# The feed-forward loop over chunks of a decoder layer, written out in straight-line code

## The edit

The loop is replaced by a Python loop that writes each of the 11 chunks out as instructions of its own, on all four engines. Counts of waits, addresses of loads and buffer numbers, worked out in registers before, become constants; the second argument of the helpers (the chunk number that picks buffers) goes, and the order of the work, the waits and the data moved stay. That biases are stored once and parameters loaded as rows holds for both kernels.

```diff
         def units_ffn(c, i, down):
             if down:
-                return U_FFN + 8 * (c + 2 if isinstance(c, int) and c < NCH - 1 or not isinstance(c, int) else NCH) \
+                return U_FFN + 8 * (min(c + 2, NCH)) \
                     + 16 * c + 4 * (i + 1)
...
-        def ffn_walk(eng, gate_up, down):
-
-            gate_up(0, 0)
-            gate_up(1, 1)
-            down(0, 0)
-            with eng.Fori(0, (NCH - 3) // 2) as j:
-                gate_up(2 * j + 2, 2)
-                down(2 * j + 1, 1)
-                gate_up(2 * j + 3, 3)
-                down(2 * j + 2, 2)
-            gate_up(NCH - 1, NCH - 1)
-            down(NCH - 2, NCH - 2)
-            down(NCH - 1, NCH - 1)
+        def ffn_walk(gate_up, down):
+
+            gate_up(0)
+            gate_up(1)
+            down(0)
+            for c in range(2, NCH):
+                gate_up(c)
+                down(c - 1)
+            down(NCH - 1)
...
-            def load(s, slot, src, k):
-
-                if not (isinstance(s, int) and s < RAW):
+            def load(s, src, k):
+
+                if s >= RAW:
                     sp.wait_ge(low_done, s - RAW + 1)
-                sp.dma_start(raw[:, slot % RAW, :].rearrange("p (k c) -> p k c", k=k), src)\
-                    .then_inc(raw_in[slot % RAW], 16)
+                sp.dma_start(raw[:, s % RAW, :].rearrange("p (k c) -> p k c", k=k), src)\
+                    .then_inc(raw_in[s % RAW], 16)
...
-            def high(s, slot, units):
-
-                act.wait_ge(raw_in[slot % RAW], 16 * ((s - slot % RAW) // RAW + 1) if isinstance(s, int) else
-                            raw_count(s, slot))
+            def high(s, units):
+
+                act.wait_ge(raw_in[s % RAW], 16 * (s // RAW + 1))
...
-                        passes(n, dn_slab(cs) + i, FC, slice(P * n, P * n + P), mix_h[:, half:half + FC, :],
+                        passes(n, dn_slab(c) + i, FC, slice(P * n, P * n + P), mix_h[:, half:half + FC, :],
                                mix_l[:, half:half + FC, :],
                                lambda: pe.wait_ge(low_done, s + 1) if n == 0 else None)
```

More of the change, by code:

```diff
@@ L393, in units_ffn @@
             if down:
-                return U_FFN + 8 * (c + 2 if isinstance(c, int) and c < NCH - 1 or not isinstance(c, int) else NCH) \
+                return U_FFN + 8 * (min(c + 2, NCH)) \
                     + 16 * c + 4 * (i + 1)
-            if isinstance(c, int) and c < 2:
+            if c < 2:
                 return U_FFN + 8 * c + i + 1
@@ L401, in gu_slab @@
         def gu_slab(c):
-            return S_FFN + 8 * c if isinstance(c, int) and c < 2 else S_FFN + 8 * c + 4 * (c - 1)
+            return S_FFN + 8 * c + 4 * max(c - 1, 0)
         def dn_slab(c):
-            return S_FFN + 8 * NCH + 4 * c if isinstance(c, int) and c == NCH - 1 else S_FFN + 8 * (c + 2) + 4 * c
-        def ffn_walk(eng, gate_up, down):
-            gate_up(0, 0)
-            gate_up(1, 1)
-            down(0, 0)
-            with eng.Fori(0, (NCH - 3) // 2) as j:
-                gate_up(2 * j + 2, 2)
-                down(2 * j + 1, 1)
-                gate_up(2 * j + 3, 3)
-                down(2 * j + 2, 2)
-            gate_up(NCH - 1, NCH - 1)
-            down(NCH - 2, NCH - 2)
-            down(NCH - 1, NCH - 1)
+            return S_FFN + 8 * min(c + 2, NCH) + 4 * c
+        def ffn_walk(gate_up, down):
[6 more added lines that the diff above has]
+            down(NCH - 1)
         @block.sync
@@ L426, in _ @@
                 sp.dma_start(xtok[:, j, :], x_prompt[0, P * j:P * j + P, :]).then_inc(x_in[j], 16)
-            def load(s, slot, src, k):
-                if not (isinstance(s, int) and s < RAW):
+            def load(s, src, k):
+                if s >= RAW:
                     sp.wait_ge(low_done, s - RAW + 1)
-                sp.dma_start(raw[:, slot % RAW, :].rearrange("p (k c) -> p k c", k=k), src)\
-                    .then_inc(raw_in[slot % RAW], 16)
+                sp.dma_start(raw[:, s % RAW, :].rearrange("p (k c) -> p k c", k=k), src)\
+                    .then_inc(raw_in[s % RAW], 16)
             for s in range(S_O):
-                load(s, s, win_v[:, :, IN_COLS[s]:IN_COLS[s] + P], KD)
+                load(s, win_v[:, :, IN_COLS[s]:IN_COLS[s] + P], KD)
             for s in range(S_O, S_FFN):
@@ L440, in _, with gate_up, down @@
                 rows = slice(8, 16) if half == 0 else slice(0, 8)
-                load(s, s, wout_v[:, rows, 2 * P * m:2 * P * (m + 1)], 8)
-            def gate_up(c, cs):
+                load(s, wout_v[:, rows, 2 * P * m:2 * P * (m + 1)], 8)
+            def gate_up(c):
                 for i in range(GU):
-                    src = (wg_v if i % 2 == 0 else wu_v)[:, :, bass.ds(c * (FC * P) + P * (i // 2), P)]
-                    load(gu_slab(c) + i, gu_slab(cs) + i, src, KD)
-            def down(c, cs):
+                    src = (wg_v if i % 2 == 0 else wu_v)[:, :, c * FC * P + P * (i // 2):c * FC * P + P * (i // 2) + P]
+                    load(gu_slab(c) + i, src, KD)
+            def down(c):
                 for i in range(DN):
-                    src = w_down[bass.ds(c * (FC * P), FC * P), 512 * i:512 * i + 512]\
+                    src = w_down[c * FC * P:(c + 1) * FC * P, 512 * i:512 * i + 512]\
                         .rearrange("(k p) n -> p k n", p=P)
-                    load(dn_slab(c) + i, dn_slab(cs) + i, src, FC)
-            ffn_walk(sp, gate_up, down)
+                    load(dn_slab(c) + i, src, FC)
+            ffn_walk(gate_up, down)
             for q in range(4):
@@ L606, in link @@
                 act.wait_ge(act_seq, seq[0])
-            def high(s, slot, units):
-                act.wait_ge(raw_in[slot % RAW], 16 * ((s - slot % RAW) // RAW + 1) if isinstance(s, int) else
-                            raw_count(s, slot))
+            def high(s, units):
+                act.wait_ge(raw_in[s % RAW], 16 * (s // RAW + 1))
                 if units is not None:
                     act.wait_ge(unit_done, units)
-                nc.scalar.activation(wh[:, slot % WH, :], raw[:, slot % RAW, :], ACT.Copy).then_inc(high_done, 1)
+                nc.scalar.activation(wh[:, s % WH, :], raw[:, s % RAW, :], ACT.Copy).then_inc(high_done, 1)
             def x_squares():
@@ L825, in x2_high @@
                     .then_inc(xgh_done, 1)
-            def raw_count(s, slot):
-                return (s - slot % RAW) * 16 // RAW + 16
             act.dma_start(small[:, :], c_small).then_inc(small_in, 16)
@@ L845, in _ @@
                 x_tile(k)
-            high(0, 0, None)
+            high(0, None)
             for k in range(KD):
@@ L850, in _ @@
                 x_high(k)
-            high(1, 1, None)
-            high(2, 2, None)
+            high(1, None)
+            high(2, None)
             for s in range(S_FFN):
                 if 0 <= s - S_AT < 8:
-                    high(s - 1 + WH, s - 1 + WH, units_through(s - 1))
+                    high(s - 1 + WH, units_through(s - 1))
                 if 0 <= s - S_AT - 2 < 8:
@@ L914, in _, with gate_up @@
                 if s < S_FFN - 1:
-                    high(s + WH, s + WH, units_through(s))
+                    high(s + WH, units_through(s))
             for m in range(8, KD):
                 x2_high(m)
-            high(S_FFN - 1 + WH, S_FFN - 1 + WH, U_FFN)
+            high(S_FFN - 1 + WH, U_FFN)
             root(4, rstd2)
-            def gate_up(c, cs):
+            def gate_up(c):
                 for i in range(GU):
@@ L929, in gate_up, with ahead, down @@
                         act.wait_ge(inner_done, n + 1)
-                        nc.scalar.activation(mix_h[:, FC * (cs % 2) + t, :], tmp[:, 4 + t % 2, :], ACT.Copy)\
+                        nc.scalar.activation(mix_h[:, FC * (c % 2) + t, :], tmp[:, 4 + t % 2, :], ACT.Copy)\
                             .then_inc(innerh_done, 1)
-                    ahead(gu_slab(c) + i, gu_slab(cs) + i, units_ffn(c, i, False))
-            def ahead(s, slot, units):
-                if isinstance(s, int) and s + WH >= N_SLABS:
+                    ahead(gu_slab(c) + i, units_ffn(c, i, False))
+            def ahead(s, units):
+                if s + WH >= N_SLABS:
                     return
-                high(s + WH, slot + WH, units)
-            def down(c, cs):
+                high(s + WH, units)
+            def down(c):
                 for i in range(DN):
-                    ahead(dn_slab(c) + i, dn_slab(cs) + i, units_ffn(c, i, True))
+                    ahead(dn_slab(c) + i, units_ffn(c, i, True))
             def y_copies(q):
@@ L950, in y_copies @@
                         .then_inc(yt_copied_a, 1)
-            ffn_walk(act, gate_up, down)
+            ffn_walk(gate_up, down)
             for q in range(4):
@@ L964, in link, with low @@
                 dve.wait_ge(dve_seq, seq[0])
-            def low(s, slot, units):
+            def low(s, units):
                 dve.wait_ge(high_done, s + 1)
```

(76 more changed lines are left out.)

## What the kernel has to compute

```python
u = rms_norm(x, norm_mix) @ w_in                 # 2048 x 5632
x = x + concat([hgrn2(u_A), swa(u_B)]) @ w_out   # 2048 x 2048
h = rms_norm(x, norm_ffn)
x = x + (silu(h @ w_gate) * (h @ w_up)) @ w_down # 2048 x 5632 twice, 5632 x 2048
```

## The kernel as it stood

| | before |
|---|---|
| median of three runs | 1463.97 us |
| profiled execution: time / span | 1461.38 / 1459.6 us |
| TensorE busy | 1430.0 us (98%), 10403 matmuls |
| TensorE weight load busy | 1380.0 us (95%) |
| VectorE busy | 760.5 us (52%) |
| ScalarE busy | 540.3 us (37%) |
| GpSimd busy | 116.3 us (8%) |
| chain that ended last, by engine | PE 97%, ACT 1%, DMA 1% |
| mean DMA rate | 159 GB/s |
| instructions in the span | 24713 |

### One profiled run, no edit

How to read it: one execution, slowest core, us unless ns; L and a number is a source line. 1 busy time by engine, 2 the same in 40 slices (tenths; PEclk the granted TensorE clock), 3 DMA queues, 4 the chain that set the end, 5 groups by cost and what they waited for, 6 DMA issues and landing times.

```text
span 1459.6 us, 24713 instructions
## 1 busy us (share of the span) xinstructions
PE 1430.0 (98%) x10403; PEld 1380.0 (95%) x10403; DVE 760.5 (52%) x937; ACT 540.3 (37%) x650; POOL 116.3 (8%) x134
## 2 busy tenths in 40 slices
PE   6999999999999999999999989999899989999998
PEld 4898999998889899999999989999899989999998
DVE  4435665564453666645545554555355544546454
ACT  7336985221123433433333323333233323233332
POOL 2010430111120026000000000000000000000000
PEclk9999999897799999999999999999999999999999
DMA  7694644533466355555655564555456545655552
GB/s 234 181 319 134 174 132 131 145 96 84 110 159 206 121 172 155 164 166 155 171 172 155 165 175 141 165 157 173 127 165 171 160 131 173 173 148 172 173 165 74
DMA packets 320198, 231.43 MB, mean 159 GB/s; under 512 B 4838, under 2 KB 291823, under 8 KB 319514
## 3 DMA queue, kind: packets, MB, share of 16 engines
q1 hardware_dynamic: 314000, 206.06, 48.8%
q0 software_dynamic: 5856, 23.59, 5.3%
q10 hardware_dynamic: 234, 0.16, 0.0%
HBM read 219.99 MB, written 14.97 MB: 161 GB/s over the span
## 4 chain that ended last, share of the span: by engine, by line
PE 97%; ACT 1%; DMA 1%; issue 0%; DVE 0%; SPq 0%; ACTq 0%; DVEq 0%
PE acc L1459 29%; PE acc L1463 28%; PE acc L1460 28%; PE mx L1624 3%; PE mx L1696 1%; PE mx L1684 1%; PE mx L1414 1%; DMA reg_qkf<-in_x_prompt_dram 1%; PE acc L1473 1%; PE acc L1479 1%; PE mx L1553 0%; PE mx L1525 0%; PE mx L1485 0%; ACT wh L614 0%; PE mx L1599 0%
## 5 line engine op out<-in xcount | busy, mean ns | idle before, releaser
L1459 PE MATMUL acc<-act_h,wh 128*128 128x288 f32 x2208 | 608.0, 303 | 11.9 <-issue 11.9
L1460 PE MATMUL acc<-act_l,wh 128*128 128x288 f32 x2208 | 604.0, 299 | 0.0
L971 DVE TENSOR_TENSOR wl<-raw,wh 128x2048 fp32r<-128x2048 f32 x192 | 440.7, 2296 | 56.4 <-PE acc L1463 50.7
L614 ACT ACTIVATE wh<-raw 128x2048 fp32r<-128x2048 f32 x192 | 366.7, 1911 | 239.7 <-PE acc L1463 227.5
L1459 PEld LDWEIGHTS acc<-act_h,wh 128*128 128x128 f32 x2208 | 424.8, 192 | 17.0 <-issue 16.2
L1460 PEld LDWEIGHTS acc<-act_l,wh 128*128 128x128 f32 x2208 | 423.6, 192 | 0.1
L1463 PE MATMUL acc<-act_h,wl 128*128 128x288 f32 x2208 | 324.0, 299 | 0.0
L1463 PEld LDWEIGHTS acc<-act_h,wl 128*128 128x128 f32 x2208 | 303.4, 190 | 4.9 <-issue 4.7
L1459 PE MATMUL acc<-mix_h,wh 128*128 128x288 f32 x832 | 228.7, 299 | 0.0
L1460 PE MATMUL acc<-mix_l,wh 128*128 128x288 f32 x832 | 227.9, 295 | 0.0
L1459 PEld LDWEIGHTS acc<-mix_h,wh 128*128 128x128 f32 x832 | 157.1, 189 | 2.4 <-issue 2.3
(11 more groups left out here) (251 smaller groups left out, 768.5 us busy)
## 6 DMA issues: line engine op xcount, KB each, us to landing
raw<-in_w_in_dram SPq DMA_DIRECT2D x44, 1024.0 KB, 5.9
raw<-in_w_gate_dram SPq DMA_DIRECT2D x44, 1024.0 KB, 5.7
raw<-in_w_up_dram SPq DMA_DIRECT2D x44, 1024.0 KB, 5.7
raw<-in_w_down_dram SPq DMA_DIRECT2D x44, 1024.0 KB, 5.1
raw<-in_w_out_dram SPq DMA_DIRECT2D x16, 1024.0 KB, 5.3
reg_x<-in_state_hgrn_dram POOLq DMA_DIRECT2D x8, 512.0 KB, 5.2
out_dram<-reg_x POOLq DMA_DIRECT2D x8, 512.0 KB, 4.4
bias_rows<-bias_line POOLq DMA_DIRECT2D x1, 3072.0 KB, 16.2
```

The source lines that it names most:

```text
L614: nc.scalar.activation(wh[:, slot % WH, :], raw[:, slot % RAW, :], ACT.Copy).then_inc(high_done, 1)
L971: nc.vector.tensor_tensor(wl[:, slot % WL, :], raw[:, slot % RAW, :], wh[:, slot % WH, :].bitcast(F32), ALU.subtract).then_inc(low_done, 1)
L1459: mm(out, w_h[:, i, cols], a_hi[:, place(i), :], start=(i == 0), stop=False)
L1460: mm(out, w_h[:, i, cols], a_lo[:, place(i), :], start=False, stop=False)
```

## On the chip

The kernel now needs 1.3% less time.

With the loop written out the kernel takes 1443.03 us (median of four runs, 1441.07 to 1446.98) beside 1460.59 us for the kernel before in the same comparison (four runs, 1455.65 to 1466.41). The ratio is 0.9871, 95% interval 0.9833 to 0.9909: 1.3% faster, by 0.9 to 1.7%.

A forecast was written before the change was run, and what follows sets the result against it. TensorE was taken to bound the kernel where the change acts, busy 98% of the span. Taking away three jumps saves 5.46 + 6.67 + 6.42 = 18.5 us; 1463.97 - 18.5 is about 1446 us, range 1440 to 1453.

The forecast's parts named there:

- 18.5 forecast: Feed-forward loop: straight-line code has no jumps, so the losses 5.46 + 6.67 + 6.42 = 18.5 us come back, all on the chain.
- 11.9 us of holes: Where the loop jumps back: three TensorE waits put down to "issue", 11.9 us in all, the longest 4.2.
- 6.6 us of slow matmuls: Behind the holes at the three jumps: 6.6 us of slow clock next to 11.9 us of holes.
- a jump costs more than its hole: At the loop's three jumps: slab starts give the whole price, 5.46, 6.67 and 6.42 us lost.
- the 1.2 GHz: TensorE between 1186 and 1196 us: busy only 6.03 us at granted clock 0.66, in part the 1.2 GHz level.
- the exit from the loop costs nothing: Last turn and loop exit, 1197.00 to 1350.52 us: 24 slabs at 6.40 us each, no loss at the exit.
- constants in place of register arithmetic would save nothing: Waits and addresses in the loop: as constants they save only sequencer work that hides behind the matmuls; no time counted.
- The way to the other side: Feed-forward fetches beside weight traffic: eleven stalls of 6.2 us, 68 us, 1514 us; slower by over 1% had chance 0.04.
- The mixer, straight-line code before: Sign from the mixer: already straight-line beside a DMA share of 0.55, TensorE busy 419.51 of 420 us.
- The premise: Written-out feed-forward loop: more different instructions must be fetched; no size was given.
- a chance of 0.26: Whole kernel: chance 0.26 of a time within 1%, beside 0.70 for faster by over 1%.

## Looking back

### Why the prediction was right

Forecast was 1446 us; 1443.03 was measured, and 1460.59 for the kernel before in that comparison: 17.6 us less by the medians and 18.5 by the starts of equal slabs in the two traces, for 18.5 forecast. That the time came out 3 us under the forecast comes from where it was counted from: 1463.97 us, the median of three runs, where the comparison has 1460.59.

- The main cause: TensorE bounds the feed-forward part, and each jump back of its own loop left it idle for 3.7 to 4.2 us. Writing the loop out took all three jumps away, and with them 11.9 us of holes and 6.6 us of slow matmuls behind them. With the loop kept on TensorE alone and written out on the three other engines the kernel took 1460.49 us beside 1463.01 for the kernel before, with three holes of 12.2 us in all; with TensorE alone written out it took 1446.54 beside 1463.01, with none, and the feed-forward slabs took the 6.40 us of the kernel after. So the other engines' loops cost nothing there.
- That a jump costs more than its hole (11.9 us of holes, 18.5 us lost) was read from the starts of the slabs and holds: 77 slabs (weight blocks of 1 MB, 48 matmuls each) take 492.80 us now for 511.27. The 6.6 us beside the holes are mostly matmuls at 0.24 us in place of 0.13, 15 to 20 behind each hole, at a granted clock of 0.50 (871.26 to 874.38 us, and 1190.88 to 1195.20). 288 columns in 0.24 us are 1.2 a ns, and over a clock of 0.50 that is 2.4: estimated at one column a cycle, these are the 1.2 GHz and the 2.4 GHz written ahead of the result. No trace gives a clock in GHz. Three plain waits of 4.1 us put into the straight-line kernel, with no jump, brought 7.1 us of the same and 1461.28 us in all, so this term belongs to the idle time and not to the jump. Who adds up the "issue" rows alone would forecast 12 us and miss a third.
- That the exit from the loop costs nothing held (24 slabs over it take 153.60 us now for 153.52); it was also the hint that counting and comparing are not what a jump costs. One instruction more at the head of TensorE's turns (BRANCH_PREFETCH_HINT in the trace), with branch and registers kept, brought the kernel to 1446.70 us beside 1463.01, the first hole to 0.54 us and the branches that jump from 5.7 to 6.2 us to 2.3 to 2.4. A TensorE loop of half as many instructions a turn, with seven jumps in place of three (its down projection reads other data of the same shape, so the output is wrong), had no hole and took 1443.58 us beside 1463.01, its branch took 0.2 us, and its instruction queue moved nothing over the jumps. So the price is put down to a fetch of the loop's head: with 2304 instructions a turn it was paid at each jump, with 1152 at none.
- That constants in place of register arithmetic would save nothing fits: the half-length loop kept its registers, and its slabs take 6.40 us too. What the announced jumps still lose, 1.1 to 1.4 us each, is not explained.
- The way to the other side, that straight-line code would stall once a chunk in its own fetches (1514 us), did not come: TensorE is idle 0.1 us of 845. The mixer, straight-line code before and without holes at the same DMA share, had pointed to that. The premise, though, that more instructions must be fetched, was wrong, without harm to the sum: the loop of 2304 instructions a turn moved 91 blocks of 16 KB, the straight line moves 82.
- What the prediction left without a cause was what a jump spends its time on; its sum didn't need that, since it took the price whole from the trace. The forecast gain (1.27%) lay close to the bound of 1%, to which a chance of 0.26 was given; the measured one, 1.3%, has an interval that reaches down to 0.9%, so by the runs this stays close.

### What to carry to other kernels

TensorE bounds this kernel, and a hardware loop on it left a hole of 3.7 to 4.2 us at each jump back with 2304 instructions a turn, and none with 1152; look for "issue" waits at the head of the loop, as many as jumps. Three things took the holes away or most of them here: to write the loop out, to halve its turn, or to announce the jump, which left 1.1 to 1.4 us a jump. The loops on the engines with slack (VectorE busy 53%, ScalarE 37%) could stay, and so could the short one. What a long loop costs on another engine that bounds a kernel was not tried. Price a hole of TensorE by the starts of equal pieces of work before and behind it, not by its own length, since the matmuls behind it, at a granted clock of 0.50, added half as much again here (6.6 us to 11.9).

### What was not expected of the hardware

It was open whether a TensorE loop of 1152 instructions a turn would stall at each of its seven jumps or at none. It took 1443.58 us and stalled at none, with 32 fewer blocks fetched than in straight-line code (50 for 82) and none from 795 to 1345 us, over all its jumps: by this count TensorE still had the instructions of the turn behind it.

In the profiled executions the spread comes from ahead of the part that was changed. The slab that starts at 839.25 us in the kernel before starts between 832.74 and 849.27 us in the seven of them, and what is behind it takes 601.5 to 601.6 us in all three without a hole. The profiled execution of the half-length loop took 1452.69 us, 9 above its median, yet its feed-forward slabs keep 6.40 us. The stretch from 300 to 400 us of the kernel after, and of that execution:

```profile
300.00:400.00 100.00, 100.00 (x600) 90.94 (x599) 54.77 (x86) 18.17 (x34) 18.40 (x14) 0.81 0.38 100
```

```profile
300.00:400.00 100.00, 100.00 (x562) 89.92 (x562) 49.53 (x74) 16.27 (x34) 17.57 (x13) 0.75 0.37 97
```

TensorE never rests in either, and the clock granted is 0.81 in one and 0.75 in the other; 38 matmuls fewer are done in the same time. Why the clock falls in a busy stretch, and by different amounts, was not tried.
